# Retention's query and key projections computed transposed, one head a group, with the rotary factors turned instead

**Trace summary.** One profiled execution on the slowest core, in us unless ns is written; L12 is line 12 of the kernel. 1 busy time (PEld: TensorE's weight loads), 2 busy tenths in 40 slices (PEclk: granted clock), 3 DMA queues, 4 the chain that ended last, 5 costly groups with the idle time before them and its releaser, 6 DMA issues.

```text
span 1154.5 us, 15810 instructions
## 1 busy us (share of the span) xinstructions
PE 1149.2 (100%) x5699; PEld 957.8 (83%) x5699; DVE 750.8 (65%) x1006; ACT 625.3 (54%) x959; POOL 67.5 (6%) x79
## 2 busy tenths in 40 slices
PE   9999999999999999999999999999999999999998
PEld 6788888888888888888898887788888888888887
DVE  5977666556684666546679779555745667566564
ACT  6687554444568555435456455556654455354444
POOL 3001100000000100000040042000000000000000
PEclk9999999999999999999999999999999999999999
DMA  9644565665554556565566555444655555665542
GB/s 307 189 143 124 173 196 186 187 192 185 165 164 163 155 194 198 182 189 193 171 194 212 168 164 163 132 113 128 181 189 188 181 177 182 188 193 187 194 151 106
DMA packets 95444, 203.48 MB, mean 176 GB/s; under 512 B 7901, under 2 KB 11637, under 8 KB 95392
## 3 DMA queue, kind: packets, MB, share of 16 engines
q1 hardware_dynamic: 94048, 199.68, 55.0%
q0 software_dynamic: 1184, 3.04, 0.9%
q10 hardware_dynamic: 160, 0.07, 0.0%
HBM read 201.70 MB, written 1.06 MB: 176 GB/s over the span
## 4 chain that ended last, share of the span: by engine, by line
PE 97%; DVE 1%; ACT 1%; DMA 0%; POOL 0%; issue 0%; ACTq 0%
PE pair L736 18%; PE pair L738 17%; PE pair L737 17%; PE pair L856 8%; PE turn_ps L856 8%; PE turn_ps L858 4%; PE pair L858 4%; PE score L736 4%; PE score L738 4%; PE score L737 4%; PE turn_ps L767 3%; PE score L949 0%; PE score L1199 0%; PE score L1200 0%; DMA raw<-in_w_in 0%; PE score L999 0%
## 5 line engine op out<-in xcount | busy, mean ns | idle before, releaser
L1793 DVE TENSOR_TENSOR w_lo<-raw,w_hi 128x1024 fp32r<-128x1024 f32 (+2 forms) x380 | 455.7, 1224 | 183.6 <-ACT w_hi L1329 182.4
L1329 ACT ACTIVATE w_hi<-raw 128x1024 fp32r<-128x1024 f32 (+2 forms) x380 | 389.7, 1049 | 233.5 <-DMA raw<-in_mlp_w 76.4
L736 PE MATMUL pair<-w_hi,a_both 128*128 128x512 f32 (+3 forms) x528 | 211.6, 401 | 0.2 <-ACT lat_sb L1374 0.2
L738 PE MATMUL pair<-w_hi,a_both 128*128 128x512 f32 (+3 forms) x528 | 203.7, 386 | 0.0
L737 PE MATMUL pair<-w_lo,a_both 128*128 128x512 f32 (+3 forms) x528 | 202.9, 384 | 0.0
L856 PE MATMUL pair<-a_both,w_hi 128*128 128x512 f32 x384 | 141.4, 395 | 0.0
L856 PE MATMUL turn_ps<-a_both,w_hi 128*128 128x512 f32 x384 | 141.1, 395 | 0.0
L738 PEld LDWEIGHTS pair<-w_hi,a_both 128*128 128x128 f32 x528 | 99.1, 188 | 20.2
L736 PEld LDWEIGHTS pair<-w_hi,a_both 128*128 128x128 f32 x528 | 99.3, 188 | 19.2 <-issue 0.7
L737 PEld LDWEIGHTS pair<-w_lo,a_both 128*128 128x128 f32 x528 | 99.4, 188 | 18.2 <-issue 1.0
L858 PE MATMUL turn_ps<-a_both,w_lo 128*128 128x256 f32 x384 | 107.6, 280 | 0.0
(11 more groups left out here) (403 smaller groups left out, 1675.6 us busy)
## 6 DMA issues: line engine op xcount, KB each, us to landing
raw<-in_mlp_w SPq DMA_DIRECT2D x128, 512.0 KB, 4.0
raw<-in_w_in SPq DMA_DIRECT2D x64, 512.0 KB, 3.7
raw<-in_w_up SPq DMA_DIRECT2D x32, 512.0 KB, 4.5
raw<-in_w_down SPq DMA_DIRECT2D x32, 512.0 KB, 4.3
raw<-in_attn_w_in SPq DMA_DIRECT2D x24, 512.0 KB, 5.8
raw<-in_mlstm_w_in SPq DMA_DIRECT2D x24, 512.0 KB, 3.7
raw<-in_w_br SPq DMA_DIRECT2D x16, 512.0 KB, 4.1
raw<-in_attn_w_out SPq DMA_DIRECT2D x8, 512.0 KB, 3.2
```

Source lines behind the costliest of these rows:

```text
L736: pe.matmul(o, hi, whi, start=start, stop=False)
L738: return pe.matmul(o, lo, whi, start=False, stop=stop)
L1329: act.activation(w_hi[:, k % RING, 0:n], raw[:, k % RING, 0:n], ACT.Copy).then_inc(hi_ready, 1)
L1793: dve.tensor_tensor(w_lo[:, k % RING, 0:n], raw[:, k % RING, 0:n], w_hi[:, k % RING, 0:n], ALU.subtract).then_inc(lo_ready, 1)
```

**Timings so far.**

| | before |
|---|---|
| time, median of 3 (range) | 1156.4 us (1155.43 to 1156.7) |
| the profiled execution's own time | 1156.29 us |
| its span in the trace | 1154.5 us |
| TensorE busy | 1149.2 us (100%) |
| VectorE busy | 750.8 us (65%) |
| ScalarE busy | 625.3 us (54%) |
| GpSimd busy | 67.5 us (6%) |
| share of TensorE in the chain that ended last | 97% |
| DMA, mean | 176 GB/s |

**Computes.**

```python
h = rms_norm(x, norm_mix)
rq, rk, rv, ... = split(h @ w_in)            # rq, rk: 256 x 1024, four heads of 256
rq = rope(rq.reshape(B, S, 4, 256), pos)     # [x1*cos - x2*sin, x2*cos + x1*sin], halves of 128
rk = rope(rk.reshape(B, S, 4, 256), pos) * (256 ** -0.5)
ro = retention(rq, rk, rv)                   # scores = q @ k.T * decay, and so on
```

**Modification.** Weights are now stationary for the query and key of retention, and the input's 512 columns (high and low part) stream past them, then its 256 high columns past the weights' low part: each head is a group of its own with two blocks of 128 outputs, and comes out with its channels on the partitions. ScalarE copies the columns of the low part, VectorE adds the others. Cosine and sine are multiplied by the norm's factor and turned once (four transposes, `trigT`); VectorE rotates each head with them straight into `rq_t` or `rk_t`. The 32 transposes of queries and keys and the eight copies behind them are gone. A weight unit holds four chunks of 256 columns instead of two of 512.

```diff
-    for name, col in (("rq0", at[0]), ("rq1", at[0] + HALF), ("rk0", at[1]), ("rk1", at[1] + HALF)):
-        group(name, win, col, HALF, "x5", DC, 2, 0)
+    for kind, col in (("rq", at[0]), ("rk", at[1])):
+        for h in range(RET_H):
+            group(f"{kind}{h}", win, col + h * RET_QK, RET_QK, "x5", DC, 1, 1, per=4)
...
+            def ret_dense(name, slots=None):
+                ps = open_pair(name)
+                def unit(u):
+                    k, c0, n = u
+                    pe.wait_ge(lo_ready, k + 1)
+                    for j in range(n):
+                        c = c0 + j
+                        for b in range(2):
+                            cols = slice((2 * j + b) * P, (2 * j + b + 1) * P)
+                            pe.matmul(ps[:, b, :], w_hi[:, k % RING, cols], a_both[:, c, :, :],
+                                      start=c == 0, stop=False)
+                            last = pe.matmul(ps[:, b, S:], w_lo[:, k % RING, cols], a_hi[:, c, :],
+                                             start=False, stop=c == DC - 1)
+                    last.then_inc(unit_used, 1)
+                run_group(name, unit, slots)
...
-            dense("rq0", {1: lambda: lat_turn(0, 2), 2: lambda: lat_turn(2, 2), 3: lambda: lat_turn(4, 1)})
-            dense("rq1", {2: lambda: ret_turn("rq0", 0), 3: lambda: ret_turn("rq0", 1)})
-            dense("rk0", {2: lambda: ret_turn("rq1", 0), 3: lambda: ret_turn("rq1", 1)})
-            dense("rk1", {2: lambda: ret_turn("rk0", 0), 3: lambda: ret_turn("rk0", 1)})
-            dense("uq0")
-            dense("uq1", {1: lambda: ret_turn("rk1", 0)})
-            dense("uq2", {1: lambda: ret_turn("rk1", 1)})
+            ret_dense("rq0", {1: trig_turn})
+            ret_dense("rq1", {0: lambda: lat_turn(0, 2), 1: lambda: lat_turn(2, 2)})
+            ret_dense("rq2", {0: lambda: lat_turn(4, 1)})
+            for name in RET_GROUPS[3:]:
+                ret_dense(name)
+            for n in range(3):
+                dense(f"uq{n}")
...
+            def copy_low(name):
+                wait_group(act, name)
+                act.wait_ge(group_dve, groups[name]["dve_end"] - 1)
+                act.activation(qk_low, group_ps(name)[:, :, S:], ACT.Copy).then_inc(group_act, 1)
...
+            def trig_scale():
+                dve.wait_ge(x_ready, x_version(5))
+                dve.wait_ge(trig_ready, 1)
+                for tt in range(TT):
+                    dve.tensor_scalar(trig_r[:, :, tt * P:(tt + 1) * P], trig[:, :, tt, 0:P], rstd[:, 5, tt:tt + 1],
+                                      None, ALU.mult).then_inc(trig_scaled, 1)
...
+                dve.tensor_tensor(qk_sum, group_ps(name)[:, :, 0:S], qk_low, ALU.add).then_inc(group_dve, 1)
...
+                mark(dve.tensor_tensor(t1, qk_sum, spread_to(trig_t[:, 1, :], 1, [2, S]), ALU.mult))
+                n = mark(dve.tensor_tensor(t2[:, 0, :], qk_sum[:, 1, :], sin, ALU.mult))
+                mark(dve.tensor_tensor(t2[:, 1, :], qk_sum[:, 0, :], sin, ALU.mult))
+                own(n)
+                mark(dve.tensor_tensor(dst[:, 0, :], t1[:, 0, :], t2[:, 0, :], ALU.subtract))
+                own()
+                dve.tensor_tensor(dst[:, 1, :], t1[:, 1, :], t2[:, 1, :], ALU.add).then_inc(ret_roped, 1)
...
-            dense("rq0", {0: shared_key, 1: lambda: split_turn("lat.0"), 2: lambda: split_turn("lat.2"),
-                          3: lambda: split_turn("lat.4")})
-            for name, before in (("rq1", "rq0"), ("rk0", "rq1"), ("rk1", "rk0")):
-                dense(name, {0: lambda before=before: ret_rotate(before)}, slice(0, 1), AHEAD_0)
-                dense(name, {2: lambda before=before: ret_copy(before, 0), 3: lambda before=before: ret_copy(before, 1)},
-                      slice(1, 4))
+            dense("rq0", {0: shared_key})
+            dense("rq1", {0: lambda: (ret_rotate("rq0"), split_turn("lat.0"))}, slice(0, 1), AHEAD_0)
+            dense("rq1", {1: lambda: split_turn("lat.2")}, slice(1, 2))
+            dense("rq2", {0: lambda: (ret_rotate("rq1"), split_turn("lat.4"))}, slice(0, 1), AHEAD_0)
+            dense("rq2", None, slice(1, 2))
+            for name, previous in zip(RET_GROUPS[3:], RET_GROUPS[2:]):
+                dense(name, {0: lambda previous=previous: ret_rotate(previous)}, slice(0, 1), AHEAD_0)
+                dense(name, None, slice(1, 2))
```

More of the change, by code:

```diff
@@ L92 @@
 NINV = RET_QK // 2 + ROPE // 2
+RET_GROUPS = [f"{kind}{h}" for kind in ("rq", "rk") for h in range(RET_H)]
 AO_UNITS = [(0, 0), (1, 0), (0, 1), (1, 1), (0, 2), (0, 3), (1, 2), (1, 3)]
@@ L241, in turns @@
     split("x5", pairs)
+    order.append(("trigT", 1, 0))
     split("lat", [2, 2, 1])
-    for name in ("rq0", "rq1", "rk0", "rk1"):
-        order.extend([(f"{name}a", 0, 1), (f"{name}b", 0, 1)])
     for name in ("mq", "mk"):
@@ L411, in build @@
         work = sb("work", [2, TT, HALF], scope=ph)
+        trig_r, trig_t, qk_low, qk_sum = (work[:, i, j, :].rearrange("p (b s) -> p b s", b=2)
+                                          for i in range(2) for j in range(2))
         mask = sb("mask", [SCORE], scope=ph)
@@ L544, in build @@
         decay_loaded = sem("decay_loaded")
+        trig_scaled = sem("trig_scaled")
         ret_roped = sem("ret_roped")
@@ L1148, in lat_turn, with trig_turn @@
                 transposed(f"lat.{c}", chunks_of(lat_sb, c, n))
[L1150 to L1154, removed]
+            def trig_turn():
+                pe.wait_ge(trig_scaled, TT)
+                transposed("trigT", [trig_r[:, i, tt * P:(tt + 1) * P] for i in range(2) for tt in range(TT)])
+            def ret_dense(name, slots=None):
[13 more added lines that the diff above has]
+                run_group(name, unit, slots)
             def ret_score(h):
@@ L1158, in ret_score @@
                     pe.wait_ge(ret_decayed, h - 1)
-                pe.wait_ge(turn_dve, turn["rk1b"]["dve_end"])
+                pe.wait_ge(ret_roped, RET_H + h + 1)
                 for j in range(2):
@@ L1618, in lat_squares, with trig_copy @@
                         square_sum(lat_sb[:, tt, cols], lat_ss[:, n, tt:tt + 1], cols, lat_sq, 2 * tt + n + 1)
[L1620 to L1625, removed]
+            def trig_copy():
+                wait_turn(act, "trigT")
+                act.activation(trig_t, turn_bank("trigT").rearrange("p (b s) -> p b s", b=2), ACT.Copy)\
+                    .then_inc(turn_act, 1)
+            def copy_low(name):
+                wait_group(act, name)
+                act.wait_ge(group_dve, groups[name]["dve_end"] - 1)
+                act.activation(qk_low, group_ps(name)[:, :, S:], ACT.Copy).then_inc(group_act, 1)
             def mla_copy(which, b):
@@ L1666, in mla_slot @@
                     mla_probs(n - 2)
-            dense("rq0", {0: lat_squares, 1: lambda: split_turn("lat.0"), 2: lambda: split_turn("lat.2"),
-                          3: lambda: split_turn("lat.4")})
[L1670 to L1676, removed]
+            dense("rq0", {0: lat_squares})
+            trig_copy()
+            copy_low("rq0")
+            dense("rq1", {0: lambda: split_turn("lat.0"), 1: lambda: split_turn("lat.2")})
+            copy_low("rq1")
+            dense("rq2", {0: lambda: split_turn("lat.4")})
+            copy_low("rq2")
+            for name in RET_GROUPS[3:]:
+                dense(name)
+                copy_low(name)
             act.wait_ge(lat_norm, 1)
@@ L1687, in empty_value @@
             def empty_value(n):
-                if n == 0:
-                    wait_turn(act, "rk1b")
-                elif n >= 2:
+                if n >= 2:
                     act.wait_ge(ret_out, n - 1)
                 else:
-                    wait_turn(act, "rk1b")
+                    act.wait_ge(ret_roped, len(RET_GROUPS))
                 empty(f"rv{n}", [work[:, n % 2, tt, :] for tt in range(TT)], scales=row_norm(5))
@@ L2239, in shared_key @@
                             trig[:, 1, :, P:], trig[:, 0, :, P:]))
+            def trig_scale():
[4 more added lines that the diff above has]
+                                      None, ALU.mult).then_inc(trig_scaled, 1)
             def ret_rotate(name):
-                n = ("rq0", "rq1", "rk0", "rk1").index(name)
@@ new lines, in ret_rotate @@
+                dve.wait_ge(turn_act, turn["trigT"]["act_end"])
+                dve.wait_ge(group_dve, groups[name]["dve_end"])
+                h = int(name[2:])
+                dst = (rq_t if name[1] == "q" else rk_t)[:, 2 * h:2 * h + 2, :]
+                t1, t2 = (l_work[:, i * HALF:(i + 1) * HALF].rearrange("p (b s) -> p b s", b=2) for i in range(2))
+                sin = trig_t[:, 0, :]
+                mark(dve.tensor_tensor(t1, qk_sum, spread_to(trig_t[:, 1, :], 1, [2, S]), ALU.mult))
@@ L2375, in _ @@
             dense("cq", None, second)
-            dense("ckv", {2: lambda: (normed(0), normed(1)), 3: lambda: (normed(2), normed(3))}, second)
```

(17 more changed lines are left out.)

**Forecast.** The prediction took TensorE's full queue to bound the kernel: 1.5 us more for the new products and 3.2 us less for 28 fewer transposes make -1.7 us, so 1154.7 us, with a range of 1152.5 to 1157.5 us.

**Outcome.** Change in run time: -0.17%.

| | before | after |
|---|---|---|
| time, median of 22 runs each (range) | 1156.42 us (1155.43 to 1157.06) | 1154.48 us (1153.01 to 1155.36) |
| ratio, with its 95% interval | | 0.9983 (0.9977 to 0.9989) |
| the profiled execution's own time | 1156.29 us | 1154.57 us |
| its span in the trace | 1154.5 us | 1152.8 us |

The kernel is 1.9 us faster, with an interval of 1.3 to 2.7 us (1156.42 x 0.0011 and x 0.0023). The time lies in the range and within 0.2%, and 0.2 us from the likeliest case.

A forecast was written before the change was run, and what follows sets the result against it.

The forecast's parts named there:

- the likeliest case: Whole kernel: 1154.7 us; chance 0.60 of a time within 0.2%.
- the prediction's two terms: On TensorE's queue: the new product form adds 1.5 us, and 28 fewer transposes give back 3.2 us.
- 28 transposes fewer give 3.2 us: On TensorE's queue: each transpose takes 0.114 us, so 28 fewer give back 3.2 us.
- The new form of products costs 1.5 us: Query and key groups on TensorE: 128 matmul pairs take 45.2 us, against 43.7 us for 192 old matmuls.
- Sum of -1.7 us: On TensorE's queue: 1.5 us added and 3.2 us given back make -1.7 us, so 1154.7 us.
- VectorE needs 9.5 to 10 us of the 11.3 us of two groups: VectorE, rotating two heads: same element count, two PSUM sums replace two copies, about 9.5 to 10 us.
- A PSUM pair, the accumulators of one group, comes free about 1.5 us after the group's last product, and has to within one group of 5.6 us: Between groups: release within 5.6 us instead of 12, against about 1.5 us of copy and sum.
- The way to the other side: Eight groups: VectorE or shorter weight rows exhaust the ring's lead, 0.6 us wait each, 4.8 us, 1159.5 us; slower chance 0.12.

**Why the prediction was right.**

The time came out near where the prediction's two terms put it (1154.7 us forecast, 1154.48 measured), by the mechanism it named: TensorE is never idle here for want of data, so the time follows the length of its queue. The main cause of the gain is that TensorE makes 28 transposes fewer; with 28 spare ones put into the changed kernel the stage (the time from TensorE's first query product to its first scores) grew from 62.05 to 65.17 us, 3.12 us or 0.111 us each. Of that the new form of products, with the weights stationary, takes back 1.26 us: with the old form put into the changed kernel, and everything else left, the stage fell to 60.79 us and the kernel took 1153.16 instead of 1154.48 us.

Point by point:

- *28 transposes fewer give 3.2 us.* Right: 3.12 us. The price was read from what four transposes add between the starts of the matmuls around them, 0.45 us, and not from the 0.27 us that each shows as its duration, which would have made 7.6 us of 28. The Trainium skill's page "TensorE: Matmul & The Clock Gate", Part 4: PE-mode transpose, gives about 275 ns for a 128 x 128 bf16 one in a kernel's context. The duration of these float32 ones agrees with that (270 to 273 ns), but in a full queue it overlaps its neighbours, and 0.11 us is what it holds them up.
- *The new form of products costs 1.5 us.* Right in sign, a little high: 1.26 us. A 512-column and a 256-column matmul together take 0.353 us in the last key group (16 such pairs in 5.65 us), as forecast, but only 0.347 us in the first query group (14 in 4.86 us); the forecast took one pace for all. Over that group's 16 pairs this makes 0.1 of the 0.24 us. Why the pace differs at the same granted clock is open.
- *Sum of -1.7 us.* The stage is 2.16 us shorter. 1.26 - 3.12 leaves -1.86; of the other 0.30 us, 0.14 is a wait that the prediction did not see. In the old kernel the scores start 0.06 us after VectorE's last copy of turned keys ends, and 0.37 us after the last product instead of 0.23. The old kernel with 24 transposes fewer brought it out: TensorE then waited 0.71 us for that copy, again started 0.06 us after it, and the kernel gained only 1.6 us (stage 1.95) where the queue had shrunk by 2.66. Removing the copies along with the transposes was therefore worth something: fewer transposes alone did not give their full price. About 0.13 of the last 0.16 us is pace: ten steps between two sets of transposes take 2.31 us in the old kernel, three times over, and 2.27 us in the kernel with the old products and no query or key transposes. Why is open, and so is the rest. The measured 1.94 us also holds the start of the stage, which lay anywhere between 603.39 and 604.17 us in seven traces; that it comes within 0.24 us of the forecast, and the stage only within 0.46 us, is in part luck.
- *VectorE needs 9.5 to 10 us of the 11.3 us of two groups.* Too low: its work on one group is 5.13 us, 10.3 us for two. The count of elements was right; what was left out is that the halved instructions start 0.34 us apart, where half of 0.61 is 0.305, and that sums and differences wait for their inputs. It cost nothing.
- *A PSUM pair, the accumulators of one group, comes free about 1.5 us after the group's last product, and has to within one group of 5.6 us.* The 1.5 us holds for the last two groups alone (1.53 and 1.52 us from the next group's opening to the end of VectorE's sum). For the second group it was 4.4 us, as VectorE was still behind from the first groups. That left 1.5 us of room at the closest opening, and so it too cost nothing.
- *The way to the other side: TensorE runs out of prepared weights, by VectorE's load or the weights' shorter rows.* It did not happen: 0 us of waiting inside the stage. One more 128 x 512 product on VectorE in each of the eight rotations left the stage at 62.05 us; two more lengthened it by 4.18 us and the kernel to 1158.48 us, slower than before. So VectorE's load can slow this kernel, and what gives way first is the release of the PSUM pairs by VectorE's sum rather than the ring of weights, between 0.61 and 1.22 us of further work a group. The shorter rows cost no time here. Whether they slow the transfers is not settled: eight query and key weight transfers of 512 KB between 605 and 650 us took a median of 4.4 us to land, and 3.7 us before, but with the same short rows it was 4.0 us in the kernel with the spare transposes and 3.7 us in the one with two more products.

The transfers of that stretch in the changed kernel:

```profile
raw<-in_w_in SPq DMA_DIRECT2D x8, 512.0 KB, 4.4
```

in the kernel before:

```profile
raw<-in_w_in SPq DMA_DIRECT2D x8, 512.0 KB, 3.7
```

and in the changed kernel with two more VectorE products:

```profile
raw<-in_w_in SPq DMA_DIRECT2D x8, 512.0 KB, 3.7
```

**What to carry to other kernels.**

Where TensorE's queue is full, price a change by the distance between starts of its instructions, with and without the thing in question between them, and not by durations; here terms of 1 to 3 us in 1156 could be forecast in this way. When a layout change trades transposes for another product form, price both: here the new form of products gave back 40% of what the removed transposes saved (1.26 of 3.12 us). Ask what waits for the last result of the removed chain, and how late the engine that frees the accumulators may be: a busy share near 100% may be a backlog with room left, and only the end of the release against the next opening tells. Here VectorE was busy for 11.69 of 12 us, and 0.61 us more of work in each of eight groups cost nothing.

**What the runs showed of the hardware that was not expected.**

- A 128 x 128 float32 transpose adds 0.111 us to a full TensorE queue while its duration reads 0.272 us. A single one between products adds 0.12 us: in the old kernel with fewer turns, neighbours two steps apart, otherwise 0.46 us, stand 0.58 us apart (635.26 to 635.84 us).
- The step of the same matmul at the same granted clock is not constant: 0.227 us for 512 columns in most of the old query and key groups, 0.231 us in them between two sets of transposes (ten steps from 624.79 to 627.10 us), 0.233 us in the latent's groups behind them (65 steps from 650.82 to 665.99 us in the changed kernel); a 512-column and a 256-column matmul together take 0.347 to 0.353 us. No run here tells why.
- A group opens 0.10 to 0.11 us after VectorE's sum has freed its PSUM pair, at six openings in the changed kernel with two more VectorE products in each rotation. The profile put three of these waits down to "issue" and one to ScalarE; only the times of the sums gave the cause.
